# Feed-forward gate and up matmuls: all wide ones of a weight piece, then all narrow ones, and the reverse in the second piece

**Profile.** The page is one execution under the profiler, slowest core; times in us unless marked ns, Lnnn a source line. Parts: engine busy times, 40 slices in busy tenths (PEclk is TensorE's granted clock), DMA queues, the critical chain, the costliest instruction groups (busy, mean ns, idle before and its releaser), DMA issues.

```text
span 1559.7 us, 19908 instructions
## 1 busy us (share of the span) xinstructions
PE 1547.0 (99%) x8182; PEld 1290.8 (83%) x8182; DVE 1098.7 (70%) x1423; ACT 805.2 (52%) x948; POOL 40.1 (3%) x28
## 2 busy tenths in 40 slices
PE   9999999999999999999999999999999999999997
PEld 7888888888888888887777888888887777888886
DVE  5778666676886667976667886667866667776666
ACT  6646444456464444664345454445664445464444
POOL 0100000001000000000020100000000020100000
PEclk9999999999999999999999999999999999999999
DMA  9525555454355554434543555554534643555451
GB/s 310 207 93 205 188 197 191 169 189 155 113 199 201 189 187 154 169 137 160 145 148 127 194 187 189 187 191 154 182 136 145 158 140 125 207 198 190 179 200 63
DMA packets 54969, 267.31 MB, mean 171 GB/s; under 512 B 18784, under 2 KB 19936, under 8 KB 25056
## 3 DMA queue, kind: packets, MB, share of 16 engines
q1 hardware_dynamic: 41504, 262.02, 46.6%
q10 hardware_dynamic: 13376, 4.02, 1.8%
HBM read 264.98 MB, written 1.05 MB: 171 GB/s over the span
## 4 chain that ended last, share of the span: by engine, by line
PE 97%; DVE 2%; DMA 1%; SPq 0%; issue 0%; ACT 0%; DVEq 0%
PE psum L553 21%; PE psum L457 18%; PE psum L459 18%; PE psum L458 18%; PE psum L557 11%; PE psum L495 5%; PE psum L897 1%; PE psum L858 1%; PE psum L840 1%; PE psum L888 1%; PE psum L846 1%; DMA raw<-in_weights 1%; PE psum L696 0%; PE psum L680 0%; DVE wl L1389 0%; PE psum L699 0%
## 5 line engine op out<-in xcount | busy, mean ns | idle before, releaser
L1389 DVE TENSOR_TENSOR wl<-raw,wh 128x2048 fp32r<-128x2048 f32 (+1 forms) x247 | 555.3, 2250 | 234.1 <-ACT wh L980 234.0
L980 ACT ACTIVATE wh<-raw 128x2048 fp32r<-128x2048 f32 (+2 forms) x249 | 465.6, 1873 | 353.0 <-PE psum L459 228.3
L553 PE MATMUL psum<-xhl,wh 128*128 128x512 f32 x1408 | 384.5, 394 | 0.0
L457 PE MATMUL psum<-wh,xhl 128*128 128x512 f32 (+2 forms) x928 | 367.8, 396 | 2.2 <-DVE xhl L1418 1.0
L459 PE MATMUL psum<-wh,xhl 128*128 128x512 f32 (+2 forms) x928 | 357.6, 385 | 0.0
L458 PE MATMUL psum<-wl,xhl 128*128 128x512 f32 (+2 forms) x928 | 357.0, 385 | 0.0
L553 PEld LDWEIGHTS psum<-xhl,wh 128*128 128x128 f32 x1408 | 243.7, 189 | 34.9
L557 PEld LDWEIGHTS psum<-xhl,wl 128*128 128x128 f32 x1408 | 215.8, 189 | 29.7
L557 PE MATMUL psum<-xhl,wl 128*128 128x256 f32 x1408 | 223.7, 281 | 0.0
L457 PEld LDWEIGHTS psum<-wh,xhl 128*128 128x128 f32 x928 | 174.4, 188 | 45.5 <-issue 11.7
L459 PEld LDWEIGHTS psum<-wh,xhl 128*128 128x128 f32 x928 | 174.3, 188 | 34.9
(11 more groups left out here) (190 smaller groups left out, 1257.2 us busy)
## 6 DMA issues: line engine op xcount, KB each, us to landing
raw<-in_weights SPq DMA_DIRECT2D x233, 1024.0 KB, 4.8
raw<-in_weights SPq DMA_DIRECT2D x10, 512.0 KB, 3.7
raw<-in_weights SPq DMA_DIRECT2D x4, 832.0 KB, 4.3
raw<-in_weights SPq DMA_DIRECT2D x12, 256.0 KB, 7.8
arena<-in_rpb ACTq DMA_DIRECT2D x32, 96.0 KB, 8.4
raw<-in_weights SPq DMA_DIRECT2D x2, 768.0 KB, 4.3
out<-arena SPq DMA_DIRECT2D x3, 256.0 KB, 3.1
x<-in_x SPq DMA_DIRECT2D x4, 128.0 KB, 3.5
```

The source lines that it names most:

```text
L457: nc.tensor.matmul(dst, lh, right(wh, slot), start=start, stop=False)
L553: nc.tensor.matmul(dst, wh[:, slot, cols], xhl[:, k0 + kk, :, :].rearrange("p a b -> p (a b)"), start=(k0, kk) == (0, 0), stop=False, skip ...
L980: nc.scalar.activation(wh[:, slot, 0:n], raw[:, slot, 0:n], ACT.Copy).then_inc(high_ready.sem, 1)
L1389: nc.vector.tensor_tensor(wl[:, slot, 0:n], raw[:, slot, 0:n], wh[:, slot, 0:n].bitcast(F32), ALU.subtract).then_inc(split_ready.sem, 1)
```

**Timings so far.**

| what | value |
|---|---|
| time, median of 3 runs | 1561.23 us (1561.19 to 1562.92) |
| profiled execution | 1561.45 us, span 1559.7 us |
| TensorE matmul busy (PE) | 1547.0 us, 99% of the span |
| VectorE busy (DVE) | 1098.7 us, 70% |
| ScalarE busy (ACT) | 805.2 us, 52% |
| granted TensorE clock, mean | 0.999 of full speed |
| line 553, wide gate and up | 1408 matmuls, 384.5 us busy |
| line 557, narrow gate and up | 1408 matmuls, 223.7 us busy |

**Task.**

```python
# block 1, each of 2 layers                     # block 2, each of 2 layers
h = rms_norm(x, norm1_g[l])                     h = rms_norm_2(x, g_mix[l])
...  # retention and stick-breaking heads       ...  # three attention branches, gated and merged
x = x + mixed @ w_out[l]                        x = x + merged @ w_o[l]
h = rms_norm(x, norm2_g[l])                     h = rms_norm_2(x, g_ffn[l])
x = x + (silu(h @ w_gate[l])                    x = x + (silu(h @ w1[l])
         * (h @ w_up[l])) @ w_down[l]                    * (h @ w3[l])) @ w2[l]
# x: (1, 256, 1024); w_gate, w_up, w1, w3: (1024, 2816); w_down, w2: (2816, 1024)
```

**Modification.** The gate-and-up piece gets two helpers, one for the four wide matmuls of a bank and one for the four narrow ones. The first piece of a turn runs the wide matmuls of all four banks, then the narrow ones of all four. The second piece runs all the narrow ones first and then all the wide ones; in the last turn of a layer it does so for the two gate banks and then for the two up banks. The number, operands and shapes of the matmuls are the same. In a second piece the gate banks' signal now comes after the wide matmuls of bank 1, so after 16 narrow and 8 wide matmuls where it came after 8 and 8. In turn 0 what is run between goes after the wide matmuls of bank 1 in the first piece, and after the narrow run in the second.

```diff
--- before.py
+++ after.py
@@ -537,30 +537,57 @@
 
                 def gate_up_half(i, q, k0, slot, groups=None, between=None):
 
+                    def place(c):
+                        return bank((up_banks(i) if c >= 2 else gate_banks(i)) + c % 2)
+
+                    def right(c, kk):
+                        return slice(kk * 512 + c * P, kk * 512 + (c + 1) * P)
+
+                    def operand_wait(c, kk):
+                        if groups is not None and c == 0 and kk % 2 == 0:
+                            pe.wait_ge(*xl_ready.by(L, groups + kk // 2 + 1))
+
+                    def wide(c):
+                        for kk in range(4):
+                            operand_wait(c, kk)
+                            mm = nc.tensor.matmul(place(c), wh[:, slot, right(c, kk)],
+                                                  xhl[:, k0 + kk, :, :].rearrange("p a b -> p (a b)"),
+                                                  start=(k0, kk) == (0, 0), stop=(k0, kk) == (4, 3),
+                                                  skip_group_check=True)
+                        return mm
+
+                    def narrow(c):
+                        for kk in range(4):
+                            operand_wait(c, kk)
+                            mm = nc.tensor.matmul(place(c)[:, 0:SEQ], wl[:, slot, right(c, kk)], xh[:, k0 + kk, :],
+                                                  start=False, stop=False, skip_group_check=True)
+                        return mm
+
                     pe.wait_ge(*split_ready.by(L, q + 1))
-                    for c in range(4):
-                        if (i, k0, c) == (1, 0, 0):
-                            pe.wait_ge(*row_ready.by(L, 1))
-                        elif (i, k0, c) == (1, 0, 2):
-                            pe.wait_ge(*tr_free.by(L, norm_n + 4))
-                        elif k0 == 0 and c % 2 == 0:
-                            pe.wait_ge(*proj_free[c // 2].by(L, U + i))
-                        dst = bank((up_banks(i) if c >= 2 else gate_banks(i)) + c % 2)
-                        for kk in range(4):
-                            if groups is not None and c == 0 and kk % 2 == 0:
-                                pe.wait_ge(*xl_ready.by(L, groups + kk // 2 + 1))
-                            cols = slice(kk * 512 + c * P, kk * 512 + (c + 1) * P)
-                            nc.tensor.matmul(dst, wh[:, slot, cols], xhl[:, k0 + kk, :, :].rearrange("p a b -> p (a b)"),
-                                             start=(k0, kk) == (0, 0), stop=False, skip_group_check=True)
-                        for kk in range(4):
-                            cols = slice(kk * 512 + c * P, kk * 512 + (c + 1) * P)
-                            mm = nc.tensor.matmul(dst[:, 0:SEQ], wl[:, slot, cols], xh[:, k0 + kk, :],
-                                                  start=False, stop=(k0, kk) == (4, 3), skip_group_check=True)
-                        if c == 1:
-                            if k0 == 4:
+                    if k0 == 0:
+                        for c in range(4):
+                            if (i, c) == (1, 0):
+                                pe.wait_ge(*row_ready.by(L, 1))
+                            elif (i, c) == (1, 2):
+                                pe.wait_ge(*tr_free.by(L, norm_n + 4))
+                            elif c % 2 == 0:
+                                pe.wait_ge(*proj_free[c // 2].by(L, U + i))
+                            wide(c)
+                            if between and c == 1:
+                                between()
+                        for c in range(4):
+                            mm = narrow(c)
+                        mm.then_inc(piece_used.sem, 1)
+                        return
+                    for cs in ((0, 1), (2, 3)) if i == FFI - 1 else ((0, 1, 2, 3),):
+                        for c in cs:
+                            narrow(c)
+                        if between:
+                            between()
+                        for c in cs:
+                            mm = wide(c)
+                            if c == 1:
                                 mm.then_inc(proj_full[0].sem, 1)
-                            if between:
-                                between()
                     mm.then_inc(piece_used.sem, 1)
 
                 def gate_up(i, q, slot):
```

**Outcome.** Change in run time: -0.33%.

The changed kernel takes 1556.70 us (median of 7 runs, 1556.14 to 1558.23) against 1562.41 us for the kernel before (1561.19 to 1563.65, 7 runs). The ratio is 0.9967 with a 95% interval of 0.9958 to 0.9976: 5.7 us faster by the medians, 3.7 to 6.6 us by the interval. In the changed kernel the wide gate and up matmuls are line 553 and the narrow ones line 562.

A forecast was written before the change was run, and what follows sets the result against it. TensorE was taken to bound the kernel; 304 fewer narrow-to-wide steps at 0.015 to 0.02 us save 4.6 to 6.1 us, with the later gate signal and the norm row adding nothing, giving 1556 us, range 1552.5 to 1560.5 us.

The forecast's parts named there:

- What bounds it: Gate-and-up pieces: TensorE sets the end, 97% of the chain; only matmul cost from start to start or a new wait counts.
- The price of a switch: Gate, up and down matmuls: each step from a narrow run to a wide one costs about 0.015 to 0.02 us.
- the step from wide to narrow: Gate and up matmuls: going from a wide run to a narrow one was said to show no price.
- The number of switches: Over 44 turns: 352 narrow-to-wide steps less 48, so 304 removed; eight a turn become one, two in the last turn.
- the sum of 4.6 to 6.1 us: Whole kernel: 304 steps removed at 0.015 to 0.02 us each, all of it saved on the path.
- The later gate signal: Second piece of a turn: signal 0.95 us later, costing nothing, as its users have several microseconds to spare.
- The matmul that spreads the norm's factors to a row: Wanted at about 137.7 us, operand ready at 137.45, so it fits; a miss costs some tenths in each of four layers.
- The way to the slow side: Runs of 32 narrow matmuls fall from 0.118 to 0.128 us: 14 us added, about 1570 us; slower by over 0.2%: 0.11.

**Why the prediction was right.**

**The cause.** The kernel got faster because TensorE loses about 0.02 us at each switch from narrow (256-column) to wide (512-column) matmuls, and the new order leaves one such switch in a turn where there were eight (two in a layer's last turn). With the old order and all matmuls 512 columns wide, the loss was gone (every group of four took 0.90 or 0.91 us, the down matmuls of a turn 5.44 us). With runs of eight and the gate signal in its old place, the kernel took 1559.49 us against 1561.90. With the old order and only the gate signal moved to its new, later time it took 1562.38 us, no change that stands clear of the noise.

A middle turn with its down matmuls, by starts in the traces (read in ns and then rounded, so the last digit can differ from that of two rounded starts):

| kernel | switches in a turn | gate and up, us | down, us | sum, us |
|---|---|---|---|---|
| wide and narrow by turns | 32 | 11.29 | 5.50 | 16.79 |
| before, runs of 4 | 8 | 11.20 | 5.49 | 16.69 |
| runs of 8 | 4 | 11.15 | 5.47 | 16.61 |
| runs of 16, wide first in both pieces | 2 | 11.11 | 5.47 | 16.57 |
| the change | 1 | 11.11 | 5.44 | 16.55 |

**What bounds it: right.** It was said that TensorE sets the end and that only start-to-start cost or a new wait could count. TensorE is 97% of the chain before and after, with no idle time before the gate and up matmuls. (Recorded durations reach up to 0.16 us past the next start, so a shorter wait doesn't show as idle; no step of a middle turn is longer than 0.24 us, though.)

**The price of a switch, 0.015 to 0.02 us: right in size, too simple in form.** From before to after, seven switches less saved (16.687 - 16.553) / 7 = 0.019 us each, and from eight to four to two it is 0.018 to 0.020 us. The prediction said that the step from wide to narrow shows no effect. It does: the steps of the first two narrow matmuls are about 8 ns shorter in all than their steady 120 ns. Behind a run of eight or more narrow ones, the steps of the wide ones are then 7, 9, 2, 6 and 4 ns longer than their steady 227 ns, 28 ns in all, and from the sixth on nothing. So the price is the difference of the two, about 20 ns. With a single wide matmul between narrow ones it is 6 ns on average. That is why a kernel that alternates wide and narrow, with four times the switches, loses only 0.09 us more in a turn's gate and up matmuls and not 0.4, and 3.4 us as a whole. In one turn of each layer of that kernel (the second) 32 such switches cost nothing at all: 11.09 us, 32 times 227 and 120 ns. So the price isn't a constant of the switch; 0.019 us is what it came to in the middle turns with runs of four and more.

**The number of switches, 304 fewer, and the sum of 4.6 to 6.1 us: right.** The trace shows 5.2 us less in the stretches of the change, of which about 1.7 us is in the down matmuls, which no longer follow narrow ones. The medians differ by 5.7 us. Not every switch was worth the full price: the first two turns of a layer went from 23.70 us to 23.57 us (23.59 us in two layers) for their 128 gate and up matmuls, though they shed as many switches as others.

**The later gate signal costs nothing, as its users have several microseconds: right in the middle turns, not at a layer's end.** It was put 0.95 us later; the copy of the gate banks starts 0.91 us later in its turn, the copy of the up banks and the next weights' split only 0.14 us later. At the end of the first three layers, though, TensorE comes to the last turn's activation just as VectorE finishes it. The two steps around its first matmul on that activation took 0.48 us before, against 0.45 us at the steady pace. With the old order and the later signal they took 0.64 us, 0.5 us in all over three layers. In the changed kernel, whose last turn is split into gate and up halves, the copy of the gate banks still starts 2.6 us before the down matmuls, but TensorE gets through these sooner: the two steps took 0.55 us, so about 0.2 us of the gain is lost again over three layers. It is a wait that the prediction put at nothing, and a small one.

**The matmul that spreads the norm's factors to a row, in a layer's first turn, nearly touches its operand but fits: right.** It was forecast to come 0.9 us earlier, at 137.7 us, with its operand ready at 137.45. Counted from the turn's first matmul it did come 0.9 us earlier (8.35 us for 9.25). It ran at 137.96 us because that turn began 0.3 us later in this execution, and the operand was ready at 137.25.

**The way to the slow side, a long narrow run at 0.128 us because a weight load takes about as long as a narrow step: it did not come, though its direction did.** The trace records a weight load at 0.19 us, well over the step, and yet a run of 32 narrow matmuls holds 120 ns each. In runs of four they averaged 118 ns, so all 1408 narrow ones got 2.0 us longer in sum (166.6 to 168.6 us), while the wide ones got 5.5 us shorter (327.2 to 321.7 us). This give-back was not a term of the sum by itself; it is inside the measured price per switch.

**What stays open.** Why a change of width delays the next wide matmuls is not shown. The runs rule out the weights' part and the PSUM bank by themselves (no loss with one width throughout), and the other engines' timing. They don't rule out the weight load: the loss is there at steps of 120 and 173 ns, both under the recorded 0.19 us of a load, and absent when all steps are 227 ns. Nor do they show why one turn that alternated the widths paid nothing.

**What to carry to other kernels.**

Where TensorE is the limit, read matmuls from start to start and compare the same group behind different neighbours: here the same four matmuls took 0.91 us after wide and 0.93 us after narrow ones. Matmuls of two widths that may be reordered freely go into long runs, with the pieces' orders mirrored so that equal widths meet. The first doubling of the run length brings 0.07 us a turn, all the rest 0.06 us. Check each signal that moves against the time when it is wanted, and above all in the last tile before a dependent stage, where 0.9 us on the signal cost 0.16 us a layer; that is where short runs are worth keeping.

**What the runs showed of the hardware that was not expected.**

At a granted clock of 1.0 (the 2.4 GHz level) the steady steps were 227 ns for 512 columns, 173 ns for 384 and 120 ns for 256, once the first few matmuls of a run were past. The section "Back-to-back issue gap" of the Trainium skill's page "TensorE: Matmul & The Clock Gate" has N/2.4 + 2.5 ns for a single gap, an estimate of 216 and 109 ns, and about 131 ns a matmul for a sustained stream of 512 columns. These traces are 11 ns above the first at both widths, and far above the second; the measurement decides.

The step depends on more than the matmul's own width: five wide ones after a narrow run were slower by 7, 9, 2, 6 and 4 ns, with the same pattern after runs of 8, 16, 24 and 32 narrow ones. A longer narrow run builds up no more of it. The two widths before it don't settle it either: alternating one by one, a wide and a narrow step took 353 ns together on average in most turns and 347 ns, the steady sum, in the second turn of each layer.
